# Attention units per third of a half tile, 12 interleaved tiles and 29 Strassen pairs

### What does this kernel compute?

```python
u = rmsnorm(x, norm_pre_w) * (1 + scale) + shift
aq, ak, av, az, mq, mk, mv, mo, mz, mg, ga, gb = split_proj(u, w_in)
att = context_attention(q, k, v, attn_sink)       # or latent_attention(...)
y_b = att * jax.nn.silu(az)
y_a, C, n, m = mlstm_branch(mq, mk, mv, mo, mz, mg, ...)
merged = sigmoid(ga) * (y_a @ w_proj_a) + sigmoid(gb) * (y_b @ w_proj_b)
out = rmsnorm(merged @ w_out, norm_post_w)
```

### Which lines change?

Four tiles move out of the attention stretch and become two more Strassen pairs: T_L1 goes from 58 to 62 and L1_TILES from 16 to 12. The last two pairs compute gate columns, so the last round of their loop is written out for the loads and stores. The rounds of the attention stretch are now thirds of a half tile: parts 0 and 1 do eight steps of the high product each (16 matmuls), part 2 the low product (16 matmuls). A kv head begins every 16 thirds, from third 11. Within a round, 10 matmuls (before: 16) stand ahead of the value products and 6 (before: 8) behind them. The split of the next half tile's weights (hi on ScalarE, lo on VectorE) moves to part 1, and hi now stands behind the copy of the transposed probabilities.

```diff
-T_PAIR, T_L1, T_L2, T_MERGE, T_OUT, T_END = 4, 58, 74, 90, 106, 122
+T_PAIR, T_L1, T_L2, T_MERGE, T_OUT, T_END = 4, 62, 74, 90, 106, 122
-L1_TILES, L2_TILES = 16, 4
+L1_TILES, L2_TILES = 12, 4
-def quarter_of(kv):
-    return 7 + 14 * kv
+def third_of(kv):
+    return 11 + 16 * kv
 def after_half(r):
-    return (r + 9) // 2
+    return (r + 13) // 3
...
+            i = PAIRS // 2 - 1
+            for b in range(2):
+                pair_pieces(T_PAIR + 2 + 2 * b, 4 * i, COL_MERGE + 2 * P * b, b == 0)
...
             for t in range(L1_TILES):
-                in_tile(T_L1 + t, 0, COL_MERGE + P * t)
+                in_tile(T_L1 + t, 0, COL_MERGE + P * (4 + t))
                 for s in (2 * t, 2 * t + 1):
                     for g in range(KV_HEADS):
-                        if s == (3 if g == 0 else after_half(quarter_of(g) - 5)):
+                        if s == (3 if g == 0 else after_half(third_of(g) - 5)):
                             key_loads(g)
...
-            for r in range(4 * L1_TILES):            # ScalarE
-                s, part = divmod(r, 2)
+            for r in range(6 * L1_TILES):
+                s, part = divmod(r, 3)
                 t = T_L1 + s // 2
-                if part == 0:
-                    hi(0, 0, 2 * T_L1 + s + 1)
                 for kv, u in units(r):
                     if 1 <= u < 11:
                         copy_pt(kv, u - 1)
+                if part == 1:
+                    hi(0, 0, 2 * T_L1 + s + 1)
...
-                if part == 0:                        # VectorE, after row_max, before normalise
+                if part == 1:
                     lo(0, 0, 2 * T_L1 + s + 1)
...
+            def high_steps(banks, wslot, k0, steps, first):
+                wh = WH[:, wslot, :].rearrange("p (k n) -> p k n", k=8)
+                for step in steps:
+                    k, x = step // 2, (XH, XL)[step % 2]
+                    for n in range(2):
+                        pe.matmul(banks[n][:, 0:HALF_TOK], wh[:, k, :], x[:, k0 + k, n * HALF_TOK:(n + 1) * HALF_TOK],
+                                  start=(first and step == 0), stop=False)
...
-                    high_products(banks, 1 - x, 8 * x, range(0, 4), x == 0)
+                if part < 2:
+                    high_steps(banks, 1 - x, 8 * x, range(8 * part, 8 * part + 5), x == 0)
                 else:
-                    high_products(banks, 1 - x, 8 * x, range(6, 8), x == 0)
                     pe.wait_ge(lo_done, 2 * t + x + 1)
-                    low_products(banks, 1 - x, 8 * x, x == 1, range(0, 4))
+                    low_products(banks, 1 - x, 8 * x, x == 1, range(0, 5))
                 for kv, u in units(r):
                     if 1 <= u < 11:
                         attend(kv, u - 1)
-                if part == 0:
-                    high_products(banks, 1 - x, 8 * x, range(4, 6), x == 0)
+                if part < 2:
+                    high_steps(banks, 1 - x, 8 * x, range(8 * part + 5, 8 * part + 8), x == 0)
                 else:
-                    low_products(banks, 1 - x, 8 * x, x == 1, range(4, 8)).then_inc(w_used, 1)
+                    low_products(banks, 1 - x, 8 * x, x == 1, range(5, 8)).then_inc(w_used, 1)
```

More of the change, by code:

```diff
@@ L36 @@
 RB_ALL = 93
-T_PAIR, T_L1, T_L2, T_MERGE, T_OUT, T_END = 4, 58, 74, 90, 106, 122
+T_PAIR, T_L1, T_L2, T_MERGE, T_OUT, T_END = 4, 62, 74, 90, 106, 122
 PAIRS = (T_L1 - T_PAIR) // 2
 RAW3_LESS = 16 * (PAIRS // 2)
-L1_TILES, L2_TILES = 16, 4
-def quarter_of(kv):
-    return 7 + 14 * kv
+L1_TILES, L2_TILES = 12, 4
+def third_of(kv):
+    return 11 + 16 * kv
 def units(r):
-    return [(kv, r - quarter_of(kv)) for kv in range(KV_HEADS) if -2 <= r - quarter_of(kv) <= 11]
+    return [(kv, r - third_of(kv)) for kv in range(KV_HEADS) if -2 <= r - third_of(kv) <= 11]
 def after_half(r):
-    return (r + 9) // 2
+    return (r + 13) // 3
 GATES_AT = [(), (0,), (1,), (2,), (3,), (4, 5), (6, 7), ()]
@@ L529, in _ @@
             pair_pieces(T_PAIR, 0, P * (T_PAIR + 2), False)
-            with sp.Fori(0, PAIRS // 2) as i:
+            with sp.Fori(0, PAIRS // 2 - 1) as i:
                 for b in range(2):
@@ L569, in _ @@
             for t in range(L1_TILES):
-                in_tile(T_L1 + t, 0, COL_MERGE + P * t)
+                in_tile(T_L1 + t, 0, COL_MERGE + P * (4 + t))
                 for s in (2 * t, 2 * t + 1):
                     for g in range(KV_HEADS):
-                        if s == (3 if g == 0 else after_half(quarter_of(g) - 5)):
+                        if s == (3 if g == 0 else after_half(third_of(g) - 5)):
                             key_loads(g)
-                        if s == (3 if g == 0 else after_half(quarter_of(g) - 3)):
+                        if s == (3 if g == 0 else after_half(third_of(g) - 3)):
                             value_loads(g)
-                        if s == after_half(quarter_of(g)):
+                        if s == min(after_half(third_of(g)), 2 * L1_TILES - 1):
                             kv_stores(g)
@@ L721, in _, with spill_pair @@
                                        GM[at:at + 4, end:end + 1]).then_inc(scan_stored, 16)
-            def spill_pair(i, j):
-                row = 4 * i + (T_PAIR + 2 * j + 2)
+            def spill_pair(i, j, row):
                 pool.wait_ge(sums, 12 * i + (6 * j + 6))
@@ L729, in spill_pair @@
                 pool.dma_start(proj[bass.ds(row * P + P, P), :], OUTS[:, 1, :]).then_inc(spilled[1], 16)
-            spill_pair(0, 0)
-            with pool.Fori(0, PAIRS // 2) as i:
+            spill_pair(0, 0, T_PAIR + 2)
+            with pool.Fori(0, PAIRS // 2 - 1) as i:
                 for j in (1, 2):
-                    spill_pair(i, j)
+                    spill_pair(i, j, 4 * i + (T_PAIR + 2 * j + 2))
+            for j in (1, 2):
+                spill_pair(PAIRS // 2 - 1, j, RB_GA + 2 * (j - 1))
             pool.wait_ge(w_used, 2 * T_L1)
@@ L747, in _ @@
                     nc.gpsimd.memset(VT[:, :, MD:MD + 1], 1.0).then_inc(ones_col, 1)
-                spill(T_L1 + t, 0, RB_GA + t)
+                spill(T_L1 + t, 0, RB_GA + 4 + t)
             def head_rows(rb, h):
@@ L1506, in gated @@
                                 ZT[:, pair, n * P:(n + 1) * P], ALU.mult).then_inc(yb_done, 1)
-            for r in range(4 * L1_TILES):
-                s, part = divmod(r, 2)
+            for r in range(6 * L1_TILES):
+                s, part = divmod(r, 3)
                 for kv, u in units(r):
```

### Where does the old version spend its time?

One profiled execution on the slowest core, in us unless ns is written; L12 is line 12 of the kernel. 1 busy time (PEld: TensorE's weight loads), 2 busy tenths in 40 slices (PEclk: granted clock), 3 DMA queues, 4 the chain that ended last, 5 costly groups with the idle time before them and its releaser, 6 DMA issues.

```text
span 2059.8 us, 33132 instructions
## 1 busy us (share of the span) xinstructions
PE 2015.0 (98%) x12802; PEld 1862.7 (90%) x12802; DVE 1210.0 (59%) x2077; ACT 704.6 (34%) x1048; POOL 110.1 (5%) x193
## 2 busy tenths in 40 slices
PE   6999999999999999999999999999999999999998
PEld 3579999999999999999899899989899999987886
DVE  5878866666666666644545543535454777772224
ACT  6764333333333333334434343223231422232221
POOL 1001000000000000000000000000000200000000
PEclk9999999999999999999999999999999999999999
DMA  9962343433333333352332314446253666643224
GB/s 342 345 196 86 102 118 108 122 108 113 107 107 107 111 115 115 106 164 61 87 92 56 103 55 132 93 128 171 73 140 81 212 210 188 188 155 124 80 77 158
DMA packets 295000, 269.40 MB, mean 131 GB/s; under 512 B 17904, under 2 KB 243944, under 8 KB 292880
## 3 DMA queue, kind: packets, MB, share of 16 engines
q1 hardware_dynamic: 282272, 214.74, 35.8%
q0 software_dynamic: 12656, 53.68, 7.3%
HBM read 230.55 MB, written 37.82 MB: 130 GB/s over the span
## 4 chain that ended last, share of the span: by engine, by line
PE 91%; DVE 4%; DMA 2%; issue 1%; ACT 1%; POOL 0%; SPq 0%; DVEq 0%; POOLq 0%; ACTq 0%
PE bank L1877 22%; PE bank L1957 11%; PE bank L1886 11%; PE bank L1950 10%; PE bank L1951 10%; PE bank L2174 10%; PE bank L1788 3%; PE bank L2025 2%; PE bank L1851 2%; PE bank L2088 2%; PE bank L1832 2%; PE bank L2079 1%; PE bank L2090 1%; PE bank L1995 1%; DMA Y<-in_x_sample_dram 1%
## 5 line engine op out<-in xcount | busy, mean ns | idle before, releaser
L1877 PE MATMUL bank<-XH,WH 128*128 128x320 f32 x1664 | 391.4, 316 | 1.5 <-issue 0.9
L1877 PE MATMUL bank<-XL,WH 128*128 128x320 f32 x1664 | 378.9, 309 | 0.0
L815 ACT ACTIVATE WH<-RAW 128x1024 fp32r<-128x1024 f32 x134 | 141.8, 1058 | 651.6 <-PE bank L1886 509.3
L931 ACT ACTIVATE WH<-RAW 128x1024 fp32r<-128x1024 f32 x176 | 186.5, 1060 | 347.2 <-PE bank L1957 275.2
L1332 DVE TENSOR_TENSOR WL<-RAW,WH 128x1024 fp32r<-128x1024 f32 x176 | 215.1, 1222 | 127.3 <-ACT WH L931 127.3
L1877 PEld LDWEIGHTS bank<-XH,WH 128*128 128x128 f32 x1664 | 276.1, 188 | 6.5 <-issue 4.1
L1877 PEld LDWEIGHTS bank<-XL,WH 128*128 128x128 f32 x1664 | 278.3, 188 | 0.0
L1886 PE MATMUL bank<-XH,WL 128*128 128x320 f32 x1664 | 266.2, 310 | 0.0
L1886 PEld LDWEIGHTS bank<-XH,WL 128*128 128x128 f32 x1664 | 248.2, 188 | 0.0
L1131 DVE TENSOR_TENSOR WL<-RAW,WH 128x1024 fp32r<-128x1024 f32 x132 | 160.8, 1220 | 140.5 <-ACT WH L815 136.2
L1951 PE MATMUL bank<-XL,WH 128*128 128x320 f32 x648 | 191.2, 309 | 0.0
(11 more groups left out here) (256 smaller groups left out, 3115.5 us busy)
## 6 DMA issues: line engine op xcount, KB each, us to landing
RAW<-in_w_in_dram SPq DMA_DIRECT2D x167, 512.0 KB, 3.8
WORK<-in_w_ada_dram SPq DMA_DIRECT2D x71, 512.0 KB, 5.0
proj_dram<-OUTS POOLq DMA_DIRECT2D x92, 320.0 KB, 2.5
RAW<-in_w_out_dram SPq DMA_DIRECT2D x32, 512.0 KB, 3.9
RAW<-in_w_ada_dram SPq DMA_DIRECT2D x25, 512.0 KB, 5.7
WORK<-proj_dram SPq DMA_DIRECT2D x20, 640.0 KB, 7.1
WORK<-proj_dram POOLq DMA_DIRECT2D x32, 320.0 KB, 3.3
RAW<-in_w_proj_a_dram SPq DMA_DIRECT2D x16, 512.0 KB, 4.9
```

The costliest lines, as they stand in the source:

```text
L815: nc.scalar.activation(WH[:, w_slot(gs), :], RAW[:, slot, :], ACT.Copy).then_inc(hi_done, 1)
L931: ins = nc.scalar.activation(WH[:, (j + p) % 2, :], pair_raw(j, p), ACT.Copy)
L1877: pe.matmul(banks[n][:, 0:HALF_TOK], wh[:, k, :], x[:, k0 + k, n * HALF_TOK:(n + 1) * HALF_TOK], start=(first and k == 0 and wi == 0), sto ...
```

### How fast was the old version?

| | |
|---|---|
| median time of three runs | 2060.58 us |
| profiled execution, its own time | 2061.41 us |
| its span | 2059.8 us |
| PE busy | 2015.0 us (98%), 12802 matmuls |
| PE weight loads busy | 1862.7 us (90%) |
| VectorE busy | 1210.0 us (59%) |
| ScalarE busy | 704.6 us (34%) |
| share of PE in the chain that ended last | 91% |
| granted TensorE clock, mean | 0.995 |

### What was predicted before the run?

TensorE was taken to set the time on both sides, at clock 1.00. A gain of 7.1 us less 5.0 of waits left some 2 us; with partial overlap of waits, 2057.5 us was forecast, range 2052.5 to 2063.

### What happened to the run time?

Slower: a run takes 1.3% more time than it did.

The changed kernel takes 2088.31 us (median of 4 runs, 2086.99 to 2092.0) against 2060.6 us: a ratio of 1.0134, with a 95% interval of 1.0122 to 1.0146. It is 27.7 us slower. One word of the description ahead of the change has to be mended: a quarter tile is 24 matmuls, not 16, so a quarter of projection lasts 3.5 us and a third of a half tile (16 matmuls) 2.35 us.

The account below looks back on a forecast made before the run.

Parts of the forecast that it names:

- Seven microseconds from the two pairs: On TensorE, two Strassen pairs (336 matmuls) replace four plain tiles (384), removing 48 matmuls from the path: 7.1 us gained.
- the loads of the first mLSTM head: After attention, whose end lies nearer the first mLSTM head, these loads should just land; no loss was counted.
- The copy of the transposed probabilities: Ahead of the value products, ten matmuls (1.47 us) fall about 0.05 us short of covering this copy, 32 times: 1.5 us.
- The normalising late in some units of part 1: In part 1, normalising follows WH and VectorE's low part, coming 0.3 us late in five or so units: 1.5 us.
- Late loads of the last kv head: Released 4 to 5 us before that head's preparation, a load lands 5.5 us after issue, behind eight others: about 2 us.
- Three waits appear: In the shortened attention rounds, copy of transposed probabilities, normalising and last kv head's loads make TensorE wait, 5.0 us together.
- strongest way to the slow side: Copy and normalising miss by 0.2 us each over 40 units, 16 us at worst, half likely; with late loads, 2065 us.

### Why was the prediction wrong?

**The measured outcome.** 2057.5 us with a range of 2052.5 to 2063 was forecast; 2088.31 us was measured, 27.7 us slower than before. The main cause: the start of a kv head needs a fixed stretch of time, not a fixed number of rounds, and the change cut that stretch. The prepare step stands two rounds ahead of the first scores in both kernels. Two quarters of projection (the round before) are 48 matmuls, 7.06 us; two thirds (the round after) are 32, 4.7 us. From the first matmul of the prepare step to the first scores takes 10.5 us in both (898.71 to 909.22 us before, 951.58 to 962.08 us after), most of it the rotary chain on VectorE. Before, the first scores came 0.06 us behind the end of that chain, without a wait: the fit was exact and no slack was left. After, TensorE waits 2.3 us at each of the four heads. The loads of a head are released by the same counting of half tiles, and came late for three heads: 5.9, 4.4 and 1.2 us. Together these are 20.6 us of idle TensorE, and the half clock behind them costs up to 12.2 us more. With only the loads of each later head moved about one tile ahead, the changed kernel took 2071.32 us, 17.0 less; with the prepare step three thirds ahead as well, 2057.26 us, another 14.1 less. And the kernel before, with nothing altered but its prepare step one round ahead of the scores in place of two, took 2085.57 us.

**Seven microseconds from the two pairs.** This held: the two pairs took 49.35 us, where four plain tiles take 56.4. So did the forecast that the loads of the first mLSTM head would still land: its first matmuls come 26.9 us later than before, no more than the delay at the end of the attention stretch.

**The copy of the transposed probabilities, 0.05 us short in 32 units, 1.5 us.** It did not occur: no wait of TensorE on it stands in the trace, with ten matmuls, 1.47 us, ahead of the value products.

**The normalising late in some units of part 1, 1.5 us.** The mechanism is there, the size is not: 0.7 us in two places in the changed kernel, 1.4 us in three once the head starts are mended.

**Late loads of the last kv head, 2 us.** The mechanism was right and the size too small: that head's prepare step waited 4.4 us for the last of its nine loads, and head 2's waited 1.2 us. The forecast had the loads released 4 to 5 us ahead of the step and landing in 5.5. In the trace the first is issued at 1193.53 us, 3.5 us ahead of the step's turn; SyncE issues the ninth only at 1198.11, and it lands 3.0 us later, 7.6 us behind the release. The time to issue nine loads, 4.6 us, is what the term lacked.

**The step that failed.** "Three waits appear" was the error: the list was made round by round, from the chains inside a unit, and it left out what happens once a head. Neither the rotary step (9.2 us) nor the gate input of head 1 (5.9 us) was in it, though both the code's distance of two rounds and the 0.69 us of each of nine rotary operations could be read beforehand. The gate input was late because its place in SyncE's list now hangs on a low part that VectorE makes behind the rotary step: SyncE's refill of a weight buffer waits for that low part, the 640 KB load stands behind the refill in the same list, and ScalarE has its sigmoid ahead of the head's first softmax. It was issued 12.7 us behind the first matmul of the prepare step, where the kernel before issued it 3.0 us ahead. Moving this load ahead, with the 32 KB of cached values that stand before it and nothing else, took the 5.9 us away and gave 7.6 us (2080.75 us), although the waits on key loads rose by 2.7 us at the same time.

**The clock was left out.** The forecast took 1.00 throughout, as in the rows of before. In the changed kernel it is at 0.50 (1.2 GHz) for some 3 to 7 us behind waits of 2.3 us and more. In the kernel before, with its prepare step one quarter late, waits of 13.9 us in all cost 24.6 us. The Trainium skill, "TensorE: Matmul & The Clock Gate", HAM oscillation — how this bites in real kernels, describes such a pattern, a wait ahead of each batch of matmuls after which the batch starts at half clock, once per tile; here it is once or twice per head, and the trace agrees in the pattern: in the changed kernel the clock fell to 0.50 behind a wait of 2.3 us at the first head.

**The sum and the strongest way to the slow side.** 7.1 us less 5.0 gives 2058.5 us; 2057.5 takes 1 us off for overlap, and no such overlap is shown. Slower by over 0.2% had a chance of 0.08. The way named for it was the copy and the normalising missing in nearly every unit, with 2065 us (its own terms, 8 and 2 us lost against 7.1 gained, give 2063.5). The slow side came, by another way: in the kernel with the same short rounds, its loads and prepare step moved ahead, TensorE is idle for 4.6 us in the attention stretch and the time is 3.7 us below that of before. The short rounds cost at most what is missing from the 7.1 us there: by the profiled spans 4.0 us were gained, so 3.1 us are lost, 1.7 of them as added waits. The other 1.4 us are not assigned.

### What carries over to other kernels?

When a loop's rounds are made shorter, look up every distance that the code counts in rounds (prepare steps, loads placed "so many rounds ahead") and turn it into microseconds of the new round; then set it beside the latency it has to cover, the once-per-head ones too. A distance that causes no wait in the old trace may have no slack at all: compare the end of the chain with the start of what needs it. And price a wait of TensorE at more than its length: here four waits of 3.5 us cost 24.6 us, with the clock at 0.50 behind each.

### What did the runs show of the hardware?

A wait of 2.3 us was enough to bring the granted clock down, but not every time. The first head has the same code in the changed kernel and in the one with the gate input of head 1, the second one, moved ahead, and the same wait of 2.3 us. In the changed kernel the clock of the slice of 20 us (the number before the last two) is 0.91:

```profile
960.00:980.00 20.00, 17.92 (x120) 0.91 0.18 49
```

and in the one with that load ahead it stays at full speed, with eleven more matmuls done:

```profile
960.00:980.00 20.00, 17.71 (x131) 1.00 0.22 66
```

With all loads about one tile ahead, three of four such waits were followed by a drop. What decides it was not tried. In the kernel before, with its prepare step one quarter late, all four waits of 3.5 us were followed by a drop. So a wait's price isn't one number: from a change of 2.7 us in idle time, the gate input moved ahead gained 7.6 us.
